# A two-block network: the second block's first two tiles by input, four differences on GpSimd, and a weight sum by two adding transfers

## The diff under test

Three edits stand in the first part of the second block, and a fourth small one later.

The first two tiles of `u` are computed by input tiles: six input tiles of the first, six of the second, and then the last two of each. The sum for the norm moves from the second tile to the third, and each wait for a bank now stands at the tile that uses the bank.

The four token differences move from DVE to POOL, ahead of all adding transfers.

S2 is no longer added by DVE. SP loads A21 into `tok_sum`, and POOL issues two adding transfers into it, A22 and A11, the second one when the first has landed (`s_kp`). ACT waits for both. The second sum stays on DVE. Waits of SP that used the first sum's semaphore now use others.

In the takes of `msgu`, `centre_values` moves from ahead of a pair of takes to between the two.

```diff
             tok_load(raw[:, 0, :], sv_w, s_raw[0])
+            e.wait_ge(s_sm, DEPTH * DOWN_DONE)
+            tok_load(tok_sum, sv_w + 2, s_kl)
             e.wait_ge(s_w, made(1))
...
-            e.wait_ge(s_bs, 1)
+            e.wait_ge(s_w, made(TOK_SV + TOK_A11))
             tok_load(raw[:, 0, :], sv_w + 3, s_raw[0])
...
-            e.wait_ge(s_bs, 2)
+            e.wait_ge(s_bs, 1)
             tok_load(raw[:, 1, :], v_w, s_raw[1])
+            e.wait_ge(s_w, made(TOK_SV + TOK_S4))
+            tok_load(tok_sum, v_w + 2, s_kl)
             e.wait_ge(s_w, made(TOK_SV + TOK_S3))
             tok_load(tok_chain[1], v_w + 2, s_k[1])
             e.wait_ge(s_w, made(TOK_SV + TOK_A22))
             tok_load(raw[:, 0, :], v_w + 1, s_raw[0])
-            e.wait_ge(s_bs, 3)
+            e.wait_ge(s_w, made(TOK_V + TOK_A11))
             tok_load(raw[:, 1, :], v_w + 3, s_raw[1])
...
+            e.wait_ge(s_sm, (DEPTH - 1) * DOWN_DONE + PLAIN_DONE)
+            for p in range(HK):
+                e.tensor_tensor(tks[:, p, 1, :], x[:, 2 * p, second_half], x[:, 2 * p, first_half],
+                                ALU.subtract).then_inc(s_td, 1)
...
                     e.dma_start(tok_chain[i], W[c + part:c + part + 1].rearrange("a p c -> (a p) c"),
                                 accum_op=ALU.add).then_inc(s_ka[i], 16)
+                e.wait_ge(s_kl, 16 * (m + 1))
+                for j, part in enumerate((3, 0)):
+                    if j:
+                        e.wait_ge(s_kp, 16 * (2 * m + j))
+                    e.dma_start(tok_sum, W[c + part:c + part + 1].rearrange("a p c -> (a p) c"),
+                                accum_op=ALU.add).then_inc(s_kp, 16)
...
-            e.wait_ge(s_bs, 1)
+            e.wait_ge(s_kp, 32)
             tok_high_after(u0 + TOK_S2, tok_sum)
...
-            tok_first_sum(0, 0)
...
-                    centre_values((2 * i + c,))
                     for d in range(2):
                         m = i * 4 + (2 * c + d)
                         take(tile(msgu, m), d, tile(msgu, m))
+                        if d == 0:
+                            centre_values((2 * i + c,))
...
-            e.wait_ge(s_w, w_in.next())
-            out_tile(0, 0, 0, xh, xl, KT, inp)
+            e.wait_ge(s_w, w_in.next(2))
+            e.wait_ge(s_mmf, taken.now())
+            product(0, 0, 0, xh, xl, range(KT - 2), inp, last=False)
+            e.wait_ge(s_mmf, taken.next())
+            product(1, 0, KT, xh, xl, range(KT - 2), last=False)
+            for d, ready in ((0, inp), (1, None)):
+                product(d, 0, KT * d + KT - 2, xh, xl, range(KT - 2, KT), ready, first=False).then_inc(s_mm, tiles.up())
```

More of the change, by code:

```diff
@@ L351, in program @@
         s_bs = sem("token_weight_sum")
+        s_kl = sem("token_sum_begun")
+        s_kp = sem("token_sum_by_dma")
         s_bd = sem("token_part_done")
@@ L667, in _ @@
             tok_load(raw[:, 0, :], v_w + 1, s_raw[0])
-            e.wait_ge(s_bs, 3)
+            e.wait_ge(s_w, made(TOK_V + TOK_A11))
             tok_load(raw[:, 1, :], v_w + 3, s_raw[1])
-            e.wait_ge(s_bs, 4)
+            e.wait_ge(s_bs, 2)
             tok_load(raw[:, 0, :], u_w, s_raw[0])
@@ L1472, in _ @@
             tok_copy(u0 + TOK_A11, 1, tok_x[1][1], tok_copy_1[1][1])
-            e.wait_ge(s_bs, 3)
+            e.wait_ge(s_kp, 64)
             tok_high_after(u0 + TOK_S2, tok_sum)
@@ L2455, in first_row_takes @@
                     copies.skip(3)
-                def token_difference(p):
-                    e.wait_ge(s_val, val.now())
-                    TT(tks[:, p, 1, :], x[:, 2 * p, second_half], x[:, 2 * p, first_half], ALU.subtract).then_inc(s_td, 1)
                 def token_sums_of(p):
@@ L2535, in tok_low_raw @@
                 tok_low(u, raw[:, u % 2, :])
[L2537 to L2540, removed]
             def tok_second_sum(slot):
@@ L2559, in centre_values @@
                            ALU.subtract).then_inc(s_vc, 1)
-            for p in range(HK):
-                token_difference(p)
             token_sums_of(0)
@@ L2605, in _ @@
             tok_low_raw(u0 + TOK_A12)
-            tok_first_sum(1, 1)
             tok_low(u0 + TOK_S1, tok_chain[0])
@@ L3484, in token_matrix @@
                 token_block(u + TOK_A22, x_, 3, False, (s_bt, 6 * m + 5))
+            e.wait_ge(s_w, w_in.next(2))
[5 more added lines that the diff above has]
+                product(d, 0, KT * d + KT - 2, xh, xl, range(KT - 2, KT), ready, first=False).then_inc(s_mm, tiles.up())
             e.wait_ge(s_w, w_in.next())
-            out_tile(0, 0, 0, xh, xl, KT, inp)
+            product(2, 1, 0, xh, xl, range(2), last=False)
+            sum_halves(0, ssr[:])
+            product(2, 1, 2, xh, xl, range(2, KT), first=False).then_inc(s_mm, tiles.up())
             e.wait_ge(s_w, w_in.next())
[L3489 to L3492, removed]
+            e.wait_ge(s_mmf, taken.next())
+            product(3, 1, KT, xh, xl, range(KT)).then_inc(s_mm, tiles.up())
             taken.skip(2)
```

## What the kernel has to compute

```python
h = _rmsnorm(x, g_pre_mix)
proj = h @ w_in
q, k, v, g, u, sv, a_ret, a_sgu = jnp.split(proj, list(np.cumsum(IN_SPLITS)[:-1]), axis=-1)
...
u = jax.nn.gelu(u)
sv = _layernorm(jax.nn.gelu(sv), sgu_ln_g, sgu_ln_b)
svc = sv.reshape(B, S // CHUNK, CHUNK, SGU_GROUPS, SGU_GW)
mixed = jnp.einsum('gpq,bnqgc->bnpgc', w_spatial, svc) + b_spatial.T[None, None, :, :, None]
y = u * mixed.reshape(B, S, SGU_W)
```

## Baseline

| what | us |
|---|---|
| median of 3 runs (lowest and highest) | 2118.97 (2118.92 to 2122.28) |
| the profiled execution's own time | 2118.45 |
| its span, from the first to the last instruction | 2116.7 |
| PE busy in the span | 2105.6 |
| DVE busy | 1724.2 |
| ACT busy | 1123.1 |
| POOL busy | 138.8 |

### One profiled run, no edit

How to read it: one execution, slowest core, us unless ns; L and a number is a source line. 1 busy time by engine, 2 the same in 40 slices (tenths; PEclk the granted TensorE clock), 3 DMA queues, 4 the chain that set the end, 5 groups by cost and what they waited for, 6 DMA issues and landing times.

```text
span 2116.7 us, 31590 instructions
## 1 busy us (share of the span) xinstructions
PE 2105.6 (99%) x12116; PEld 1834.5 (87%) x12116; DVE 1724.2 (81%) x2648; ACT 1123.1 (53%) x1853; POOL 138.8 (7%) x185
## 2 busy tenths in 40 slices
PE   9999999999999999999999999999999999999998
PEld 7888889999888888889999888888888899888887
DVE  7999988788877999988788878765676669877887
ACT  5788555555535688556555436643355444222354
POOL 0010001111010011001111010000000000000000
PEclk9999999999999999999999999999999999999999
DMA  5221246776323222237776226432222231222552
GB/s 196 71 81 66 83 123 182 178 181 173 110 95 126 74 68 79 81 113 191 178 180 178 99 106 209 139 120 98 81 98 90 100 140 48 98 94 99 189 179 100
DMA packets 62196, 258.93 MB, mean 122 GB/s; under 512 B 7616, under 2 KB 8384, under 8 KB 42880
## 3 DMA queue, kind: packets, MB, share of 16 engines
q1 hardware_dynamic: 47968, 225.81, 30.2%
q0 software_dynamic: 13824, 31.46, 8.8%
q10 hardware_dynamic: 288, 0.14, 0.0%
HBM read 251.48 MB, written 2.10 MB: 120 GB/s over the span
## 4 chain that ended last, share of the span: by engine, by line
PE 97%; DVE 2%; ACT 1%; issue 1%; DMA 0%; POOL 0%; SPq 0%; DVEq 0%; ACTq 0%
PE mm L3081 20%; PE mm L3083 20%; PE mm L3082 20%; PE sp L3081 10%; PE sp L3083 10%; PE sp L3082 10%; PE sp L3338 1%; PE ob L3366 1%; PE sp L3353 1%; PE ob L3346 1%; PE misc L3083 1%; PE misc L3081 1%; PE misc L3082 1%; PE sp L3355 0%; PE ob L3083 0%
## 5 line engine op out<-in xcount | busy, mean ns | idle before, releaser
L3081 PE MATMUL mm<-in_hi,w_hi 128*128 128x512 f32 (+1 forms) x1520 | 535.1, 352 | 2.3 <-DVE in_lo L1872 1.0
L3083 PE MATMUL mm<-in_hi,w_lo 128*128 128x512 f32 (+1 forms) x1520 | 530.1, 349 | 0.0
L3082 PE MATMUL mm<-in_lo,w_hi 128*128 128x512 f32 (+1 forms) x1520 | 530.0, 349 | 0.0
L3081 PEld LDWEIGHTS mm<-in_hi,w_hi 128*128 128x128 f32 x1520 | 285.6, 188 | 43.1 <-issue 4.5
L3083 PEld LDWEIGHTS mm<-in_hi,w_lo 128*128 128x128 f32 x1520 | 285.5, 188 | 37.5
L3082 PEld LDWEIGHTS mm<-in_lo,w_hi 128*128 128x128 f32 x1520 | 285.7, 188 | 35.5
L849 ACT ACTIVATE w_hi<-w_raw 128x2048 fp32r<-128x2048 f32 (+2 forms) x95 | 176.8, 1861 | 171.9 <-PE mm L3083 132.3
L1838 DVE TENSOR_TENSOR w_lo<-w_raw,w_hi 128x2048 fp32r<-128x2048 f32 (+1 forms) x94 | 206.1, 2193 | 75.6 <-ACT w_hi L849 67.3
L1098 ACT ACTIVATE w_hi<-w_raw 128x512 fp32r<-128x512 f32 x206 | 126.7, 627 | 188.7 <-DVE w_raw L2252 88.1
L3081 PE MATMUL sp<-in_hi,w_hi 128*128 128x256 f32 (+1 forms) x560 | 183.7, 328 | 0.0
L3083 PE MATMUL sp<-in_hi,w_lo 128*128 128x256 f32 (+1 forms) x560 | 183.5, 328 | 0.0
(11 more groups left out here) (652 smaller groups left out, 4838.9 us busy)
## 6 DMA issues: line engine op xcount, KB each, us to landing
w_raw<-in_w_dram SPq DMA_DIRECT2D x132, 1024.0 KB, 4.8
w_raw<-in_w_dram SPq DMA_DIRECT2D x85, 512.0 KB, 6.3
w_raw<-in_w_dram POOLq DMA_DIRECT2D x44, 256.0 KB, 4.2
w_third_sum<-in_w_dram SPq DMA_DIRECT2D x44, 256.0 KB, 6.7
w_third_sum<-in_w_dram POOLq DMA_DIRECT2D x44, 256.0 KB, 4.9
w_raw<-in_w_dram SPq DMA_DIRECT2D x8, 768.0 KB, 4.1
w_chain<-in_w_dram SPq DMA_DIRECT2D x6, 1024.0 KB, 6.6
og<-in_w_dram SPq DMA_DIRECT2D x4, 1024.0 KB, 6.1
```

The lines of the kernel that those rows point to most:

```text
L3081: MM(out, ah, bh, start=first, stop=False, **kw)
L3082: MM(out, ah, bl, start=False, stop=False, **kw)
L3083: return MM(out, al, bh, start=False, stop=last, **kw)
```

## Timing with the edit

New time over old: 1.009, so slower.

The change makes the kernel slower: 2138.36 us (median of 6 runs, 2137.4 to 2139.77) against 2118.94, a ratio of 1.009 with a 95% interval of 1.0079 to 1.01. The profiled execution after took 2138.91 us, 20.46 more than the one before. In the experiments the lines shift by a few more.

A forecast was written before the change was run, and what follows sets the result against it. PE, busy for nearly the whole span, was taken to bound the kernel. The profiled 2118.45 + 14.8 (late sums, S4) - 0.9 (`msgu` pause) gave 2132.4; 1.5 for the clock made it 2134 us, range 2121 to 2143.

The forecast's parts named there:

- late sums: S2 of `sv` and `v` waits for the adding transfers: 2124 to 2143 us, most likely 2134; chance 0.72.
- The first pair: First tiles of the second block: all three pauses go, 2.55 us, but the gain is not seen in the total.
- The differences: Four subtractions on POOL take 3.0 us together, delaying the adding transfers; DVE loses 1.43 us of work.
- The sum of `sv`: Last add landed at 1325.6, PE starts S2 at 1330.0: 6.3 us later than before.
- the rates of the earlier trace rows: Adding transfers move 0.22 MB/us alone; beside plain loads each queue moves 0.13 MB/us.
- The 4.4 us from ACT to PE: Ahead of S2: time from ACT's release by the sum to PE's start, high and low part, 4.4 us.
- the rival that sums land in time: Adds as fast as plain loads, so only gains stay: 2115.5 us; chance 0.08.
- A12 of `sv`: Block ahead of S2 in `sv`: PE ends it at 1315.7; no wait ahead of it was priced.
- The sum of `v`: Last add lands 1371.6, PE starts S2 of `v` at 1376.0: 13.9 us late.
- part of the wait may stand at A12: In `v`, part of the wait may stand at A12's weights; the start of S2 stays the same.
- The pauses of 0.9 us ahead of each S4: DVE's second sum is no longer ahead: 1.2 us of pause against 0.33 us, + 0.9 in each matrix.
- the low figure: PE at 1.2 GHz behind the stalls: 1.5 us in all, as the second stall is broken up.

The follow-up runs named there:

- that run: The whole change with 36 matmuls into a spare bank, read by nobody, ahead of each S2: 2136.56 us, ratio 1.0088.
- the better one: POOL issues both adds into the sum ahead of chain 1's add; otherwise the whole change: 2123.79 us; with the differences on DVE too: 2120.9 us.

## Review

### Why the prediction was right, and where its steps missed

The forecast was 2134 in 2121 to 2143, slower with 0.81; the time is 2138.4. The mechanism is the one it named first: late sums.

**The first pair.** Right: no pause is left, and its gain is not seen in the total. Alone it gave 1.0 us by the medians and not 2.55, since A12 waits next.

**The differences.** Missed: four subtractions take 4.71 us and not 3.0, and three of the four over 1 us. Half the columns was not the wrong guess for one alone, as the first took 0.74 us; what the sum left out is that the two engines slow each other. DVE was to lose only what it no longer does, but its instructions beside them take 0.46 and 0.53 us longer in the rows shown above, and two more do the same. The Trainium skill has a rule for it (SBUF — State Buffer, Who interferes with whom): a VectorE instruction with two inputs in SBUF contends with a GpSimd instruction that reads SBUF. The rows above agree. In the whole change this is hidden by the wait ahead of S2; with the differences alone on POOL the two together cost 1.9 us.

**The sum of `sv`.** Forecast to release ACT at 1325.6, measured 1328.20: 2.6 late. Of these 1.7 are the subtractions and 0.6 the first block's end in this execution; the transfers themselves are within 0.3 us, and that is partly luck. From the issue of chain 0's add to that of the sum's last add it took 23.8 us where 24.9 were forecast, so the rates of the earlier trace rows, 0.22 alone and 0.13 MB/us shared, did well; the last add took 9.8 us and not 8.3, with plain loads still beside it that the forecast did not have there. The two misses offset. The 4.4 us from ACT to PE was 4.36. Of the rival that sums land in time nothing is left: the last adds took 9.8 and 8.0 us from issue to ACT. The Trainium skill's sum for a transfer by GpSimd (DMA: Bandwidth & Descriptors, Anatomy of one DMA) gave an estimate of 4.4 us, and the rows, 8.3 us alone, do not agree with it for transfers that add.

**A12 of `sv`.** Missed: no wait was forecast here. Its load lands at 1308.2, and PE waits 1.48 us. The load itself is hardly slower, 12.4 us against 12.1; it went out 2.7 us later, behind the low parts that DVE made more slowly beside the subtractions (before, then after):

```profile
1293.12 0.33 SPq L645 DMA_DIRECT2D w_raw<-in_w_dram  x1
```
```profile
1295.83 0.33 SPq L647 DMA_DIRECT2D w_raw<-in_w_dram  x1
```

With the differences on DVE it went out at 1293.03, and PE waited 0.6 us. The pause is used up in the wait that follows.

**The sum of `v`.** From the issue of chain 1's load (1344.56) to the start of S2 36.4 us passed, 34.7 were forecast; that load was issued 3.3 us later than forecast (2.6 from the sum of `sv`, and slow matmuls less the pause that did not come ahead of S4). Missed in the 1.7 us between: the add was to move from 1.5 us behind its issue, ahead of the load of A12, and moved nothing until 1354, 4.3 us behind it, while the load went first. Right that part of the wait may stand at A12 and that the start of S2 stays: in the kernel of before with the sum alone it stood there, and moved there by one wait it cost 8.56 in place of 8.51.

**S4 and the clock.** The pauses of 0.9 us ahead of each S4 did not come, as S2 ran slowly enough to hide them; they stand there once PE is kept at work. Net the clock costs 1.8 us by the medians of that run, each known to some 2 us, and 2.4 by the traces; 1.5 were forecast on top of two such pauses. One reason given for the low figure did not hold: the second stall was not broken up, PE stood 8.51 us in one piece, and thirteen slow starts followed.

**The total.** Forecast 15.4 us over the profiled execution before, measured 20.46: 2.6 more by S2 of `sv`, 2.4 more from there to S2 of `v`, 0.1 behind it. No one step carries the miss: the price of POOL's subtractions is 1.7 us of it, the transfers of `v` another 1.7, slow matmuls 0.7 and this execution's first block 0.6.

### What to carry to other kernels

An edit that takes work from a busy engine and gives it to a queue moves a due time, not only a load: count what stands ahead of it in that queue, and order the queue by when each result is wanted. Here one place in POOL's list was worth 14.6 us, and four small subtractions 7 us in the old order and 3 in the better one. And a pause of PE that is removed is worth only what the next operand's margin lets through, so read the margin of the next two blocks before adding up the pauses.

### What was not expected of the hardware

VectorE's instructions with two inputs in SBUF ran 1.4 to 1.8 times as long beside GpSimd's subtractions (1.22 to 1.75, 0.69 to 1.15 and 0.68 to 1.21 us), and GpSimd's of one size took from 0.74 to 1.70 us, the two engines ending by turns.

A plain load and an adding transfer issued within 0.2 us of each other do not start together: twice the load landed in 5.6 and 5.9 us and the add took 12.2 and 12.5. So it was in the kernel before, with the add 0.33 us ahead (7.0 and 11.7). With the add 1.0 and 1.6 us ahead the load took 12.7 and 14.2, and the add 10.1 and 9.6.

PE's granted clock was 1.00 in the stretch of 1327, with PE standing since 1323.8, and 0.50 from 1329 on; back at work from 1332.56, its starts stayed 0.43 us apart until 1335.72, and behind the second wait, from 1380.94, until 1386.65.
